# A hybrid decoder layer on eight cores: ten unread 512-column products in each of the sixteen halo units

## The chip, the cores and the metric

The kernel is one program that runs on all 8 cores of a Trainium2 chip (two dies of four cores). Each core computes half of the query rows of one sequence; the cores exchange nothing during the run. The metric is the device time of the slowest core, in microseconds (us).

## What is computed

The reference is one decoder layer: adaLN conditioning, a mixer whose heads are partly stick-breaking attention and partly gated linear attention (GLA), an output projection with a LayerNorm, and a convolutional GLU with a second LayerNorm. The part that the change sits in is the stick-breaking attention:

```python
def one_block(args):
    qi, i = args
    z = jnp.einsum('bhqd,bhkd->bhqk', qi, kf) * scale
    causal = key_pos[None, :] < q_pos[:, None]
    log_beta = jax.nn.log_sigmoid(z)
    log_one_minus = jnp.where(causal, jax.nn.log_sigmoid(-z), 0.0)
    tail = lax.cumsum(log_one_minus, axis=3, reverse=True) - log_one_minus
    w = jnp.where(causal, jnp.exp(log_beta + tail), 0.0)
    return jnp.einsum('bhqk,bhkd->bhqd', w, vf)
...
h = x * (1.0 + scale_f) + shift_f
conv = sum(gp[:, i:i + S, :] * conv_w[i] for i in range(CONV_WIDTH)) + conv_b
```

The convolution is causal and three wide, so the first rows of each 128-row block need the last two rows of the block before, which belong to the other core of the sequence. The kernel computes these 32 rows (two for each of 16 blocks) on both cores. They are the halo.

## The kernel before

A program in Python, `make_plan`, writes one list of steps, `PL.items`, and each engine's program walks that list and issues its own share of each step. So the order is fixed by the list, and each engine works strictly in it. Two kinds of entries alternate: attention iterations (`("I", n)`), and up to a few other steps behind each.

**The attention iteration.** A unit is one pair of heads, 512 queries (fewer near the diagonal) and 128 keys. In iteration n TensorE does `z(n+2)` (scores, two products), `av(n)` (weights times values, eight products of 65 columns) and `neg(n+1)` (the sum over later keys, two products). ScalarE does in its iteration n the exponential of unit n+1 (tile ES), the second exponential of unit n (tile WT) and the logarithm of unit n+1 (tile SP). TensorE's `z(n+2)` waits for WT of unit n, and `neg(n+1)` for SP of unit n+1. So TensorE and ScalarE hand work to and fro.

**The halo units.** After all GLA work is done (`sw`), sixteen halo units run between the attention iterations 154 to 182, beside the first output projection (steps `dT`, `dO`, `dS`, `dR`, `dN`). Halo unit u covers 256 keys for 8 heads and 32 rows:

- `hz(u)`, TensorE: 8 products of 64 columns (scores, L1068) and two of 256 columns that add the mask (L760), into bank 6
- `he(u)`, ScalarE: exponential and logarithm, which wait for `hz(u)`
- `hn(u)`, TensorE: three products of 256 columns (L760) into the same bank
- `hw(u)`, ScalarE: exponential, which then frees bank 6
- `hv(u)`, TensorE: sixteen products of 65 columns on 32 of the array's columns (L756), into bank 7, which it shares with `dT` and `dO`; VectorE reads the result

`halo_and_first_out` lists them as the groups [`hv(u-1)`, `hz(u)`, `he(u)`], [a step of the output projection], [`hn(u)`, `hw(u)`], [another step]. In the list that results, one iteration mostly holds a `hv`/`hz`/`he` place and the next one a `hn`/`hw` place: that is so for `hz(3)` to `hz(14)`. Three iterations hold both (`hn(u-1)`, `hw(u-1)`, `hv(u-1)`, `hz(u)`, `he(u)` in a row), for u = 1, 2 and 15. `hz(0)` and `hv(15)` stand alone.

Almost all TensorE work goes through two helpers, `mm` (line 756) and `more` (line 760, a product that adds to what a bank holds); all of ScalarE's activations have the line 1176. The tiles of the halo units lie in ARENA, so their rows read ARENA<-PP, PP being the PSUM banks. The change leaves the numbers alone by which `make_plan` decides how many groups stand behind an iteration (`step_weight`).

Of the kernel before, what the change touches and what calls it, by code (L numbers as in the profile page):

```python
# [527 lines left out]
def build_program():  # L528
# [45 lines left out]
    KT = KTS[:, :].rearrange("p (h n) -> p h n", h=4)  # L574
# [36 lines left out]
    IDB = CBF[:, B_ID:B_ID + 128]  # L611
# [142 lines left out]
    def tensor_program(e):  # L754
        def mm(out, lhsT, rhs, start, stop):
            return e.matmul(out, lhsT=lhsT, rhs=rhs, start=start, stop=stop)  # L756

        def more(out, lhsT, rhs):

            return e.matmul(out, lhsT=lhsT, rhs=rhs, start=False, stop=True, skip_group_check=True)  # L760

        def bank_free(key):
            b, k = B[key], K[key]
            if k > 0:
                e.wait_ge(free[b], k)
            return PB[b]
# [289 lines left out]
                i.then_inc(sm["fdc"], 1)  # L1056


        def hz(u):
            key = ("hz", u)  # L1060
            if u == 0:
                e.wait_ge(sm["ld_hm"], 16)
            bank = bank_free(key)
            for k2 in range(2):
                kb = 2 * u + k2
                for hp in range(4):
                    c0 = k2 * 256 + hp * 64
                    e.matmul(bank[:, c0:c0 + 64], lhsT=KT[:, hp, kb * 128:(kb + 1) * 128], rhs=QTHZ[:, hp, :],  # L1068
                             start=k2 == 0 and hp == 0, stop=True, skip_group_check=True)
            for k2 in range(2):  # L1070
                kb = 2 * u + k2
                i = more(bank[:, k2 * 256:(k2 + 1) * 256].rearrange("p (h q) -> p h q", h=8), IDB,
                         HMB[:, kb, :].unsqueeze(1).to_broadcast([P, 8, 32]))
            i.then_inc(full[B[key]], 1)
# [8 lines left out]
        def hv(u):  # L1083
            key = ("hv", u)
            hzk = ("hz", u)
            e.wait_ge(free[B[hzk]], K[hzk] + 1)
            bank = bank_free(key)
            for h in range(8):
                a, x = h % 4, h // 4
                for k2 in range(2):  # L1090
                    c0 = k2 * 256 + h * 32
                    i = mm(bank[32 * a:32 * a + 32, x * 65:(x + 1) * 65], WTH[:, c0:c0 + 32], VA[:, 2 * u + k2, h, :],
                           k2 == 0, k2 == 1)
            i.then_inc(full[B[key]], 1)
# [30 lines left out]
        for pos, (kind, arg) in enumerate(PL.items):  # L1125
# [16 lines left out]
            elif k in GLA_JOBS:  # L1142
                gla(k, arg[1])
            elif k == "mg":
                mg(arg[1])
            elif k == "dT":
                dT(*arg[1:])
            elif k == "dO":
                dO(*arg[1:])
            elif k == "dX":  # L1150
                dX(*arg[1:])
            elif k == "eG":
                eG(*arg[1:])
            elif k == "eU":
                eU(*arg[1:])
            elif k == "fD":
                fD(*arg[1:])
            elif k == "hz":
                hz(arg[1])
            elif k == "hn":  # L1160
                hn(arg[1])
            elif k == "hv":
                hv(arg[1])
            elif k == "hT":
                hT()
            elif k == "hO":
                hO(arg[1])
            elif k == "hX":
                hX()
            elif k == "hG":  # L1170
                hG(arg[1])
# [1048 lines left out]
    with nc.Block() as block:  # L2220
        @block.tensor
        def _(e):
            tensor_program(e)

        @block.scalar
        def _(e):
            scalar_program(e)

        @block.vector
        def _(e):  # L2230
            vector_program(e)

        @block.gpsimd
        def _(e):
            gpsimd_program(e)

        @block.sync
        def _(e):
            sync_program(e)
# [127 lines left out]
```

## Time and profile before

| | us |
|---|---|
| median of 3 runs | 2311.56 |
| the runs | 2308.06, 2311.56, 2350.71 |
| the profiled execution | 2318.51 |
| its span on the slowest core (core 0) | 2316.9 |
| spans of the eight cores | 2286.5 to 2316.9 |
| halo stage on core 0, from its first product to the attention unit behind its last | 1022.35 to 1217.78 |

All times below are microseconds from the start of the span on core 0. In a row of the order of time, the two numbers ahead of the engine are start and duration of the group of instructions, and the square bracket is the idle time ahead of it with what ended it. Products overlap in the array by about 0.17 us, so the distance between starts is a product's price, and not its duration.

### The profile page before, as it was taken

To read this page: it belongs to the slowest core of one execution; us is meant where nothing else is said; L and a number is where in the kernel's file an instruction comes from. 1 tells how busy PE (TensorE), PEld (TensorE's weight loads), DVE (VectorE), ACT (ScalarE), POOL (GpSimd) and SP (SyncE) were. 2 spreads that over 40 slices of the span, in tenths; PEclk is the share of its full clock that TensorE was granted. 3 is DMA by queue.
4 is the path that set the end of the run, shared out by engine and by line. 5 is a ranking of instruction groups with operands and counts; after the bars stand their busy time and mean duration, and the time that the engine had idled before them with its cause. 6 is when DMAs were issued, how large, how long until landed. Compare 5 with 4: busy or idle time off the path is not lost.

```text
span 2316.9 us, 34728 instructions; the slowest of 8 cores (2286.5 to 2316.9 us)
## 1 busy us (share of the span) xinstructions
PE 1534.9 (66%) x9156; PEld 731.3 (32%) x9320; DVE 1355.8 (59%) x2644; ACT 1081.6 (47%) x1557; POOL 684.8 (30%) x535
## 2 busy tenths in 40 slices
PE   1594768677867785535545777865787766964974
PEld 1242334334333333312222333322333323421431
DVE  4344666567667665533455887538688546814752
ACT  0043336535655475544554786745688611500330
POOL 1256537644323431000021222014211124314223
PEclk9896989778968896657766898977899977998998
DMA  8645534532544251040002665352122452564454
GB/s 216 148 94 152 115 80 101 152 84 57 128 135 98 57 132 46 12 132 10 3 1 38 128 129 127 103 167 76 42 78 76 119 181 94 138 185 150 120 147 143
DMA packets 134689, 242.78 MB, mean 105 GB/s; under 512 B 26131, under 2 KB 36164, under 8 KB 132454
## 3 DMA queue, kind: packets, MB, share of 16 engines
q1 hardware_dynamic: 115222, 203.45, 28.9%
q0 software_dynamic: 19280, 37.10, 10.5%
q8 instruction: 85, 1.39, 0.2%
q14 instruction: 102, 0.84, 0.1%
HBM read 245.45 MB, written 32.15 MB: 120 GB/s over the span
## 4 chain that ended last, share of the span: by engine, by line
PE 36%; DVE 27%; issue 15%; DMA 10%; ACT 7%; POOL 4%; DVEq 1%; SPq 1%; ACTq 0%; POOLq 0%
PE PP L756 30%; DVE ARENA L1367 6%; DVE OACC L1364 5%; DVE ARENA L1364 5%; DMA ARENA<-wd_s 5%; DVE ARENA L1361 5%; PE PP L760 4%; POOL ARENA L1878 3%; ACT ES L1176 2%; ACT WT L1176 2%; ACT ARENA L1176 2%; DMA ARENA<-xt 1%; DMA KT<-w_ada 1%; DVE ARENA L1370 1%; ACT SP L1176 1%
## 5 line engine op out<-in xcount | busy, mean ns | idle before, releaser
L756 PE MATMUL PP<-ARENA 128*128 128x512 bf16 (+5 forms) x4307 | 998.0, 382 | 263.4 <-DMA ARENA<-wd_s 67.3
L1878 POOL TENSOR_TENSOR ARENA<-ARENA 128x512 f32<-128x512 f32 (+3 forms) x286 | 442.0, 1548 | 1093.9 <-DVE ARENA L1361 575.1
L756 PEld LDWEIGHTS PP<-ARENA 128*128 128x128 bf16 (+2 forms) x4408 | 420.6, 103 | 813.9 <-issue 471.6
L1176 ACT ACTIVATE ES<-PP 128x1024 f32<-128x1024 f32 (+3 forms) x320 | 285.3, 892 | 373.5 <-PE PP L760 255.2
L1176 ACT ACTIVATE WT<-PP 128x1024 bf16<-128x1024 f32 (+3 forms) x320 | 285.3, 892 | 30.4 <-PE PP L760 29.9
L1176 ACT ACTIVATE SP<-ES 128x1024 bf16<-128x1024 f32 (+3 forms) x320 | 296.8, 928 | 0.7 <-issue 0.6
L756 PE MATMUL PP<-QT,KT 64*128 64x512 bf16 (+3 forms) x640 | 134.8, 400 | 229.7 <-ACT WT L1176 229.3
L1176 ACT ACTIVATE ARENA<-ARENA 128x512 f32<-128x512 f32 (+1 forms) x330 | 207.7, 629 | 159.6 <-DVE ARENA L1364 135.7
L1364 DVE TENSOR_TENSOR OACC<-OACC,FA 128x512 f32<-128x512 f32 (+3 forms) x304 | 226.2, 744 | 32.4 <-DVE FA L1361 1.1
L1361 DVE TENSOR_SCALAR FA<-PP 128x8 f32<-128x8 f32 (+3 forms) x304 | 49.4, 163 | 333.1 <-PE PP L756 329.6
L1364 DVE TENSOR_TENSOR OACC<-OACC,PP 128x512 f32<-128x512 f32 (+3 forms) x304 | 183.4, 603 | 32.0 <-DVE OACC L1364 0.5
L760 PE MATMUL PP<-SP,CBF 128*128 128x512 bf16 (+3 forms) x577 | 186.8, 401 | 18.4 <-ACT SP L1176 9.4
L756 PE MATMUL PP<-VA,WT 128*128 128x65 bf16 x2176 | 137.2, 208 | 76.1 <-DVE OACC L1364 75.1
L1176 ACT ACTIVATE ARENA<-PP 128x512 f32<-128x512 f32 (+4 forms) x129 | 56.6, 464 | 265.1 <-PE PP L756 158.8
L756 PEld LDWEIGHTS PP<-VA,WT 128*128 128x128 bf16 x2176 | 103.6, 107 | 137.3 <-issue 137.0
L756 PEld LDWEIGHTS PP<-QT,KT 64*128 64x128 bf16 x640 | 35.6, 95 | 352.0 <-issue 347.9
L1367 DVE SCALAR_TENSOR_TENSOR ARENA<-PP,SMALL,ARENA 128x508 f32<-128x508 f32 (+1 forms) x176 | 131.0, 744 | 19.5 <-DVE ARENA L1367 0.9
L1367 DVE SCALAR_TENSOR_TENSOR ARENA<-ARENA,PP 128x512 f32<-128x512 f32 (+1 forms) x66 | 43.5, 684 | 158.1 <-PE PP L756 147.9
L1176 ACT ACTIVATE DST<-DST 128x1 f32<-128x1 f32 x64 | 13.0, 203 | 246.1 <-DVE DST L1641 243.1
L756 PE MATMUL PP<-CF,ARENA 128*128 128x128 f32 (+2 forms) x320 | 62.1, 361 | 63.2 <-DVE ARENA L1367 47.7
L1939 POOL TENSOR_SCALAR ARENA<-ARENA,CACT 128x512 f32<-128x512 f32 x56 | 93.6, 1672 | 29.5 <-DMA ARENA<-w_ada 28.5
L1370 DVE COPY ARENA<-PP 128x512 f32<-128x512 f32 (+6 forms) x120 | 66.3, 552 | 49.1 <-PE PP L756 40.4
(99 smaller groups left out, 1229.4 us busy)
## 6 DMA issues: line engine op xcount, KB each, us to landing
ARENA<-wd_s SPq DMA_DIRECT2D x176, 256.0 KB, 3.2
ARENA<-xt SPq DMA_DIRECT2D x96, 256.0 KB, 4.0
ARENA<-wg_s SPq DMA_DIRECT2D x66, 256.0 KB, 2.7
ARENA<-wu_s SPq DMA_DIRECT2D x66, 256.0 KB, 2.7
ARENA<-w_ada SPq DMA_DIRECT2D x64, 256.0 KB, 3.2
ARENA<-wfm POOLq DMA_DIRECT2D x48, 256.0 KB, 4.8
ARENA<-wtm POOLq DMA_DIRECT2D x12, 1024.0 KB, 10.1
ARENA<-w_down SPq DMA_DIRECT2D x44, 256.0 KB, 3.4
```

The source lines that it names most:

```text
L756: return e.matmul(out, lhsT=lhsT, rhs=rhs, start=start, stop=stop)
L760: return e.matmul(out, lhsT=lhsT, rhs=rhs, start=False, stop=True, skip_group_check=True)
L1176: return e.activation(out=out, in_=in_, func=func, bias=bias, scale=scale)
L1361: return e.tensor_scalar(out=out, in0=in0, scalar1=s1, scalar2=s2, op0=op0, op1=op1)
L1364: return e.tensor_tensor(out=out, in0=in0, in1=in1, op=op)
L1367: return e.scalar_tensor_tensor(out=out, in0=in0, scalar=scalar, in1=in1, op0=op0, op1=op1)
L1370: return e.tensor_copy(out=out, in_=in_)
L1878: return e.tensor_tensor(out=out, in0=in0, in1=in1, op=op)
L1939: e.tensor_scalar(out=st, in0=st, scalar1=CACT[:, b:b + 1], scalar2=None, op0=ALU.mult, op1=ALU.bypass).then_inc(pp, 1)
```

## The change

A helper `spin(bank, n)` is added to TensorE's program. It issues n products of 512 columns, with the 128x128 identity as the stationary operand and the first 512 columns of KT as the moving one, into the given bank. `hz(u)` calls it for six products ahead of its own first one, behind its wait for the bank; `hv(u)` calls it for four, behind its two waits. Nobody reads what they write: the first real product of `hz` and of `hv` starts its bank anew. That is 16 x 10 = 160 products on each core. No other engine, no wait and no transfer changes.

```diff
+        def spin(bank, n):
+
+            for _ in range(n):
+                mm(bank[:, :], IDB, KT[:, 0, 0:512], True, True)
+
         def hz(u):
             key = ("hz", u)
             if u == 0:
                 e.wait_ge(sm["ld_hm"], 16)
             bank = bank_free(key)
+            spin(bank, 6)
             for k2 in range(2):
                 kb = 2 * u + k2
                 for hp in range(4):
...
             e.wait_ge(free[B[hzk]], K[hzk] + 1)
             bank = bank_free(key)
+            spin(bank, 4)
             for h in range(8):
                 a, x = h % 4, h // 4
                 for k2 in range(2):
```

On TensorE's queue the place of `hv(0)` and `hz(1)` then reads as follows: the three products of `hn(0)`, the four new ones, `hv(0)`, the six new ones, `hz(1)` with its mask, and the scores of the next attention unit.

```order
 L760 MATMUL PP<-SP,CBF 128x512 x2
 L760 MATMUL PP<-ARENA,CBF 128x256 x3
+L756 MATMUL PP<-KT,CBF 128x512 x4
 L756 MATMUL PP<-VA,ARENA 32x65 x16
-L1068 MATMUL PP<-QTHZ,KT 128x64 x8
+L756 MATMUL PP<-KT,CBF 128x512 x6
+L1074 MATMUL PP<-QTHZ,KT 128x64 x8
 L760 MATMUL PP<-ARENA,CBF 128x256 x2
 L756 MATMUL PP<-QT,KT 128x512 x2
```

Ten products now stand between `hn(0)` and the scores of the next unit; the real ones keep their order.

## Rows read from the trace of the kernel before

**Rows 1.** The page: the span, and the chain that ended last by engine

```profile
span 2316.9 us, 34728 instructions; the slowest of 8 cores (2286.5 to 2316.9 us)
PE 36%; DVE 27%; issue 15%; DMA 10%; ACT 7%; POOL 4%; DVEq 1%; SPq 1%; ACTq 0%; POOLq 0%
```

**Rows 2.** Stretches, TensorE alone: length, busy time, granted clock, DMA share, GB/s

```profile
core 0: us, PE busy (x), PEclk, DMA share, GB/s
1022.00:1049.00 27.00, 12.39 (x114) 0.50 0.57 194
1022.00:1218.00 196.00, 99.13 (x879) 0.67 0.09 30
1218.00:1280.00 62.00, 33.06 (x215) 0.68 0.22 40
2200.00:2240.00 40.00, 35.59 (x157) 0.97 0.45 133
```

**Rows 3.** Waits of ScalarE in the halo stage: total, times, longest

```profile
ACT ARENA L1176 <- PE PP L760: 106.3, 32, 17.3
```

**Rows 4.** Order of time, a hv/hz place at the low clock

```profile
1118.23 0.61 PE L756 MATMUL PP<-QT,KT 64*128 64x512 bf16 x2 [2.72 <-ACT WT L1176]
...
1119.20 1.04 PE L760 MATMUL PP<-SP,CBF 128*128 128x512 bf16 x2
...
1120.18 0.42 PE L756 MATMUL PP<-VA,ARENA 128*32 128x65 bf16 x16
...
1120.53 0.61 PE L1068 MATMUL PP<-QTHZ,KT 128*128 128x64 bf16 x8
...
1120.95 0.56 PE L760 MATMUL PP<-ARENA,CBF 128*128 128x256 bf16 x2
...
1121.67 0.60 ACT L1176 ACTIVATE ARENA<-PP 128x512 f32<-128x512 f32 x1 [2.64 <-PE PP L760]
...
1125.01 0.61 PE L756 MATMUL PP<-QT,KT 64*128 64x512 bf16 x2 [3.50 <-ACT WT L1176]
```

**Rows 5.** Order of time, a hv/hz place at the high clock

```profile
1132.43 0.39 PE L756 MATMUL PP<-QT,KT 64*128 64x512 bf16 x2 [2.72 <-ACT WT L1176]
...
1134.39 0.38 PE L760 MATMUL PP<-ARENA,CBF 128*128 128x256 bf16 x2
...
1138.27 0.53 PE L756 MATMUL PP<-QT,KT 64*128 64x512 bf16 x2 [3.50 <-ACT WT L1176]
```

**Rows 6.** Order of time: weight loads of 512-column products (dO), and 133 products

```profile
1127.26 0.15 PEld L756 LDWEIGHTS PP<-ARENA 128*128 128x128 bf16 x1 [0.28 <-issue]
1127.68 0.15 PEld L756 LDWEIGHTS PP<-ARENA 128*128 128x128 bf16 x1 [0.28 <-issue]
...
2199.74 29.30 PE L756 MATMUL PP<-ARENA 128*128 128x512 bf16 x133
```

**Rows 7.** Single microseconds of TensorE, columns as in rows 2

```profile
1114.00:1115.00 1.00, 1.00 (x5) 0.75 0.00 0
1121.00:1122.00 1.00, 0.52 (x5) 0.83 0.06 16
1124.00:1125.00 1.00, 0.00 (x0) 0.87 0.00 0
1138.00:1139.00 1.00, 0.73 (x8) 0.70 0.00 0
1141.00:1142.00 1.00, 0.72 (x4) 0.59 0.00 0
```

**Rows 8.** Order of time, TensorE: hz(0), hv(0), hv(15) and behind it

```profile
1022.35 0.59 PE L1068 MATMUL PP<-QTHZ,KT 128*128 128x64 bf16 x8 [14.96 <-DMA ARENA<-hmask]
...
1030.35 0.42 PE L756 MATMUL PP<-VA,ARENA 128*32 128x65 bf16 x16 [0.94 <-ACT ARENA L1176]
...
1216.06 0.42 PE L756 MATMUL PP<-VA,ARENA 128*32 128x65 bf16 x16 [1.00 <-ACT ARENA L1176]
...
1217.78 0.61 PE L756 MATMUL PP<-QT,KT 64*128 64x512 bf16 x2 [1.30 <-ACT WT L1176]
```

**Rows 9.** Order of time, TensorE: the burst that began ahead of 1114

```profile
1110.34 0.61 PE L756 MATMUL PP<-QT,KT 64*128 64x512 bf16 x2 [2.86 <-ACT WT L1176]
```

## The prediction

> **What bounds the kernel now.** I read the page first, then the stretches, then the waits of the halo stage, and last its order of time. The page says that TensorE holds the largest part of the chain that ended last, 36% of a span of 2316.9 us, with VectorE at 27% [rows 1]. That is an average over unlike stages, so the stage of the change has to be read by itself. The halo stage lasts from 1022.35 to 1217.78 on core 0, some 195 us. TensorE is busy for 99.13 of 196 us there, and its granted clock is 0.67 on average [rows 2]. The clock has two levels, 0.50 (1.2 GHz) and 1.00 (2.4 GHz), so it stood at the high one for a third of the stage.
>
> A TensorE that is half idle need not be off the path. The question is who waits for it. ScalarE waits in this stage 32 times, 106.3 us in all, for a product of L760, which is the end of `hz` or of `hn` [rows 3]. And the order of time shows TensorE waiting in turn for ScalarE: in one `hv`/`hz` place it issues scores, values, sums, `hv(u-1)`, `hz(u)` and the mask without a hole from 1118.23 to 1121.5, ScalarE starts 0.16 us later, at 1121.67, and the next scores can go only at 1125.01, after 3.50 us of idle TensorE [rows 4]. The two engines work one after the other, and the period of such a place, 6.78 us, is the sum of both. Whatever is put on TensorE ahead of the mask's product moves ScalarE's start, and with it everything behind: both engines work in a fixed order, so nothing else can slip into the hole.
>
> **What the change adds, place by place.** 160 products, no wait, no transfer, nothing moved. They stand ahead of `hv(u-1)` and `hz(u)`, and so on the path. The only candidate for cover is a wait of TensorE that already stands behind them. The 3.50 us do not count, since that wait begins only when `hz` has ended.
>
> The price of one product is the distance between starts. At the low clock, two loads of the output projection's products stand at 1127.26 and 1127.68, 0.42 us apart, which I take as 0.427 since 512 columns at 1.2 GHz are that [rows 6]. In the dense stretch late in the kernel, where the clock is 0.97, 133 such products take 29.30 us, 0.22 each [rows 2, 6]. The ten products of a place therefore cost between 2.2 and 4.27 us, and the whole of the 160 between 35 and 68 us, before any cover and before anything that a faster clock gives back. Each of the projection's products loads other weights than the one before, and these prices hold for it, so the repeated load of the identity adds nothing.
>
> Where between the ends? It depends on when the clock rises. Three rises show it. The burst that began at 1118.23 saw it in the microsecond 1121 to 1122, whose mean of 0.83 puts the rise at 1121.3, 3.1 us into the burst. The one that began at 1138.27 saw it at 1141.8 (mean 0.59), 3.5 us in. The one that began at 1110.34 saw it at 1114.5 (mean 0.75), 4.2 us in [rows 4, 5, 7, 9]. Today the rise comes about when the place's work is over, and the high clock is spent on waiting.
>
> *The twelve ordinary places,* `hz(3)` to `hz(14)`. The first four new products begin 1.95 us into the burst (1118.23 to 1120.18, rows 4). A rise at 3.1 us leaves 2.7 of the ten at the low clock: 2.7 x 0.427 + 7.3 x 0.22 = 2.8 us. A rise at 4.2 us leaves 4.5: 1.9 + 1.2 = 3.1 us. The real products behind the rise become cheaper. At the low clock the stretch from the sums' start to ScalarE's start takes 2.47 us (1119.20 to 1121.67); from `hz` on, 1.14 us of it. The same place at the high clock is 5.84 us long instead of 6.78 [rows 4, 5], and about 0.4 us of these 0.94 lie in `hz` and the mask. So a place that begins at the low clock pays some 2.5 us net. A place that begins at the high clock pays 2.2. A place whose clock falls soon after its start, or rises late, pays 3 to 4. I take 2.55 for the mean: 12 x 2.55 = 30.6 us.
>
> *The three doubled places,* `hz(1)`, `hz(2)` and `hz(15)`. Ahead of `hv` TensorE waits 0.94 us for `hw` [rows 8], so the burst is broken, and the clock stays at 0.50 throughout 1022 to 1049 [rows 2]. Counting a rise 3.1 to 4.2 us from `hv`'s four products on, 7 to 8 of the ten go at the low clock: 7.7 x 0.427 + 2.3 x 0.22 = 3.8, less 0.4, is 3.4 us. Three of them: 10.2 us.
>
> *The two ends.* `hz(0)` waits for the mask's transfer and has TensorE idle for 14.96 us ahead of it [rows 8]; its six products stand behind that wait and not inside it, at the low clock: 6 x 0.427 = 2.6 us. The four of `hv(15)` have real cover: behind `hv(15)` TensorE waits 1.30 us for ScalarE [rows 8]. They cost 1.71 - 1.30 = 0.4 us. Without that cover it would be 1.7.
>
> *What the iteration behind gains.* Today the clock is back at 0.50 after each wait of 3.50 us: it fell at 1124.9, just ahead of 1125.01, and at 1138.4, just behind 1138.27 [rows 4, 5, 7]. With a burst that goes on for one to two and a half microseconds after the rise, it should outlast the wait more often. The next iteration holds up to eight projection products, two of sums and three of `hn`, worth about 1.2 us if the clock stays. I give this to a third of the twelve: -4 us. The ends of this term are 0 and about -14.
>
> The sum is 30.6 + 10.2 + 2.6 + 0.4 - 4 = 39.8 us, say +40. The stage goes from 195 to about 235 us. Behind it the list continues as before, 40 us later, with no wait there that the delay could fill, since all later work of all engines hangs on the same list. The profiled execution of 2318.51 us would become 2358. It lies 7 us above the median of the runs; against the median the forecast is 2311.56 + 40 = **2352 us**, +1.7%.
>
> A rule of the Trainium skill speaks for more. First the row: in the dense stretch 2200 to 2240, with the same program on all eight cores, the granted clock is 0.97 [rows 2]. The page "TensorE: Matmul & The Clock Gate" (Part 1) states that a peak-current limiter takes a die to 13/16 of the clock once three of its cores run dense matmuls. By that rule each of the roughly hundred high-clock products would cost 0.26 instead of 0.22 us, and the sum would be 4 us more.
>
> **The rivals.**
>
> *The clock never rises in the places.* In favour: it stayed at 0.50 for 27 us at the stage's start, though TensorE was busy for 12.39 of them [rows 2]. Against: in the ordinary places it rises already without the new products [rows 7]. Then 156 x 0.427 + 0.4 = 67 us, no gain, 2378 us, +2.9%, slower by over 2%. It decides if bursts of 7 us do not raise it where bursts of 3.3 us do.
>
> *The high clock stays through the whole stage and pays for itself; not slower.* The added products would have to keep it up across the 3.50 us waits. TensorE's busy time of 99.13 us at a mean clock of 0.67 is some 66 us at the low level [rows 2], so at most 33 us come back; the sums' wait for ScalarE keeps part of it, and I take 26. The cost is 156 x 0.22 = 34 us. Net +8, and +1 with the full 33. Stretches behind, now at 0.68 from 1218 to 1280 [rows 2], could give a few more. So 2312 to 2320 us, no change that can be measured. For it: the clock rises in bursts of this kind. Against: it has so far fallen after each 3.50 us wait, and these waits stay. It decides from the point where nearly every scores product behind such a wait finds the high clock.
>
> *The limiter.* Three or more cores of each die are in this stage together, and their products would run at 13/16 of the high clock. A granted clock of 0.8 inside the bursts would show it. The time would be 2311.56 + 44 = 2356 us. The rows speak against it (0.97 in a denser stretch). The page is the one named above.
>
> *The products cost nothing.* They might run beside ScalarE's work. This needs them to be issued during the 3.50 us wait, but their queue is strictly ordered and `he` waits for what stands behind them. 2312 us.
>
> **How the numbers follow.** The forecast's case 0.78, with its own range from 2342 to 2364 (the places' 2.2 to 3.2 us, the gain behind them from 0 to -14). All at the low clock 0.06, clock kept up 0.11, limiter 0.03, nothing 0.02. The range reaches to 2332 and to 2374: below it lie most of the kept-clock and nothing cases, above it the low-clock case. A difference of 2% is 46 us here, and that is about what a measurement of this kernel can tell from no change. Over it lies the low-clock case with 0.06, about a fourth of the forecast's case and half of the limiter's, together 0.27. Faster by over 2% is 0.01: no term can reach -46 us.
>
> **What the profile of the changed kernel would show.** A group of 156 to 160 products PP<-KT,CBF of 128x512 on L756, with 40 to 50 us of distance between starts in all. ScalarE's wait for L760 up from 106 to about 145 us in the stage. The stage's length at about 235 us, its granted clock at 0.75 to 0.8, and its DMA idle as now. In an ordinary place the clock rises during the first four or the following six products. The time from the mask to the next scores stays at 3.5 us. I am wrong if the stage's clock stays at 0.67 or below (cost towards 60 us), or if it goes over 0.9 and the scores behind each wait start at the high clock (cost under 20 us), or if the delay does not arrive at the end of the kernel because a later stage had slack.

## The result, and the profile after

The changed kernel took 2359.73 us in the median of 9 runs, against 2311.42 us for the kernel before in the runs beside it. The ratio is 1.0204, with a 95% interval from 1.0176 to 1.0232: slower by 2.0%, some 47 us; whether by more or less than 2% the interval leaves open. Three of the nine runs and two of the ten beside them fell into a slower state that most kernels here show in some runs, and the ratio goes by the others alone (means 2357.9 and 2310.7 us), as do all ratios below. The profiled execution has a span of 2368.4 us on core 0 (51.5 more than before); the mean span of the eight cores went from 2299.0 to 2341.7 us, by 42.7.

The page after, its span and its chain by engine, answers to [rows 1]:

```profile
span 2368.4 us, 35044 instructions; the slowest of 8 cores (2327.3 to 2368.4 us)
PE 37%; DVE 26%; issue 14%; DMA 9%; ACT 7%; POOL 3%; SPq 2%; DVEq 1%; ACTq 0%; POOLq 0%
```

Hardly anything in it says what happened: TensorE's share of the chain rises by one point. The stretches of TensorE on core 0 say more (length, busy time, granted clock, DMA share, GB/s). They answer to [rows 2]; the first is the whole halo stage, from its first unread product to the scores behind `hv(15)`, the second its start, the third what follows it:

```profile
1030.84:1278.01 247.17, 149.86 (x1033) 0.72 0.07 25
1030.80:1057.00 26.20, 16.63 (x102) 0.57 0.55 202
1278.00:1340.00 62.00, 32.09 (x216) 0.72 0.22 40
```

The stage grew from 195.4 to 247.2 us on core 0, as much as the kernel. What stands ahead of the stage and behind it kept its length on the mean of the cores: 1016.6 us before and 1016.1 now ahead of the stage, 1085.8 and 1085.6 behind it. So the whole difference is made inside the stage, and no later stage takes any of it back. (Core 0 alone came to the stage 8.5 us later than before and had 8.7 us less behind it.)

ScalarE's waits in the stage answer to [rows 3] (total, times, longest), read over 1022 to 1270:

```profile
ACT ARENA L1183 <- PE PP L760: 152.4, 31, 16.6
```

They were 106.3 us. The extra 46 us are TensorE's new work ahead of ScalarE's start.

Now the place that answers to [rows 4], `hv(7)` and `hz(8)`, in the order of time of TensorE on core 0:

```profile
1151.51 0.39 PE L756 MATMUL PP<-QT,KT 64*128 64x512 bf16 x2 [2.72 <-ACT WT L1183]
...
1153.22 1.91 PE L756 MATMUL PP<-KT,CBF 128*128 128x512 bf16 x4
1155.06 0.42 PE L756 MATMUL PP<-VA,ARENA 128*32 128x65 bf16 x16
1155.42 1.71 PE L756 MATMUL PP<-KT,CBF 128*128 128x512 bf16 x6
1156.96 0.40 PE L1074 MATMUL PP<-QTHZ,KT 128*128 128x64 bf16 x8
...
1161.07 0.39 PE L756 MATMUL PP<-QT,KT 64*128 64x512 bf16 x2 [3.50 <-ACT WT L1183]
...
1162.66 3.08 PE L756 MATMUL PP<-ARENA 128*128 128x512 bf16 x7
1165.54 0.81 PE L760 MATMUL PP<-ARENA,CBF 128*128 128x256 bf16 x3
1169.07 0.39 PE L756 MATMUL PP<-QT,KT 64*128 64x512 bf16 x2 [2.73 <-ACT WT L1183]
```

The four products stand from 1153.22 to 1155.06, 0.46 us each (low clock), the six from 1155.42 to 1156.96, 0.26 each (mostly high). The place is 9.56 us long, from scores to scores; it was 6.78. The wait for ScalarE is 3.50 us, unchanged to the hundredth. The single microseconds of the same stretch, columns as in [rows 7] (0.50 is the low level throughout, 1.00 the high one):

```profile
1152.00:1153.00 1.00, 0.47 (x9) 0.76 0.00 0
1153.00:1154.00 1.00, 1.00 (x3) 0.50 0.00 0
1155.00:1156.00 1.00, 1.00 (x19) 0.53 0.00 0
1156.00:1157.00 1.00, 1.00 (x8) 1.00 0.00 0
1161.00:1162.00 1.00, 0.74 (x10) 1.00 0.00 0
1162.00:1163.00 1.00, 0.93 (x4) 0.88 0.00 0
1163.00:1164.00 1.00, 1.00 (x4) 0.50 0.00 0
1166.00:1167.00 1.00, 0.35 (x2) 0.91 0.00 0
```

The clock rises at 1155.9, in the middle of the ten. It now outlasts the wait of 3.50 us, so the next scores, at 1161.07, find it high. But it falls at 1162.8, and the projection's products behind run at the low clock to their end. In the kernel before, the corresponding group began at the low clock and saw the rise in its midst, at 1128.2:

```profile
1126.83 2.55 PE L756 MATMUL PP<-ARENA 128*128 128x512 bf16 x8
```

```profile
1128.00:1129.00 1.00, 1.00 (x5) 0.92 0.00 0
```

So this `hn` place, whose first scores now find the high clock, became longer and not shorter: 8.00 us (1161.07 to 1169.07) for 7.42 (1125.01 to 1132.43, rows 4 and 5). The price is in the groups of the output projection's 512-column products on core 0, first in the kernel before (1022 to 1218), then after (1015 to 1275), there beside the unread ones; the numbers behind the bar are busy time and mean ns of one:

```profile
L756 PE MATMUL PP<-ARENA 128*128 128x512 bf16 x61 | 21.7, 515 | 0.7 <-issue 0.7
```

```profile
L756 PE MATMUL PP<-KT,CBF 128*128 128x512 bf16 x149 | 54.0, 509 | 19.6 <-DMA ARENA<-hmask 11.7 <-ACT ARENA L1183 3.4 <-DVE ARENA L1374 2.0
L756 PE MATMUL PP<-ARENA 128*128 128x512 bf16 x61 | 26.3, 605 | 0.5 <-issue 0.4
```

On core 0 the projection's products became longer, 605 instead of 515 ns. On core 1 they became shorter than on any core before, where they took 515 to 558 ns:

```profile
L756 PE MATMUL PP<-ARENA 128*128 128x512 bf16 x64 | 21.2, 491 | 0.0
```

The cores fall into two sets. On cores 1, 3, 5 and 6 these products take 484 to 492 ns and the stage 234.8 to 236.9 us; on cores 0, 2, 4 and 7 they take 572 to 605 ns and the stage 242.6 to 247.2 us. On the mean of the cores the products did not change (538 ns before, 537 after).

### The profile page after: what moved, and what is told of

Its sections match the earlier page's. It is cut to its first block, busy times and chain, and to the rows that moved or that the text cites. A ratio compares the mean times of both kernels' runs of the same rounds, so it can differ in the third digit from the quotient of the medians.

```text
span 2368.4 us, 35044 instructions; the slowest of 8 cores (2327.3 to 2368.4 us)
## 1 busy us (share of the span) xinstructions
PE 1583.1 (67%) x9312; PEld 748.1 (32%) x9480; DVE 1348.9 (57%) x2644; ACT 1081.4 (46%) x1557; POOL 684.4 (29%) x535
## 4 chain that ended last, share of the span: by engine, by line
PE 37%; DVE 26%; issue 14%; DMA 9%; ACT 7%; POOL 3%; SPq 2%; DVEq 1%; ACTq 0%; POOLq 0%
PE PP L756 31%; DVE ARENA L1374 5%; DVE OACC L1371 5%; DVE ARENA L1371 5%; DVE ARENA L1368 5%; PE PP L760 4%; DMA ARENA<-wd_s 4%; POOL ARENA L1885 3%; ACT ES L1183 2%; ACT WT L1183 2%; ACT ARENA L1183 2%; ACT SP L1183 1%; DMA VA<-w_ada 1%; DVE ARENA L1377 1%; DMA ARENA<-w_out 1%
## 5 line engine op out<-in xcount | busy, mean ns | idle before, releaser
L1371 DVE TENSOR_TENSOR OACC<-OACC,FA 128x512 f32<-128x512 f32 (+3 forms) x304 | 220.2, 724 | 32.5 <-DVE FA L1368 1.1
L760 PE MATMUL PP<-SP,CBF 128*128 128x512 bf16 (+3 forms) x581 | 187.8, 401 | 19.0 <-ACT SP L1183 12.4
L1183 ACT ACTIVATE DST<-DST 128x1 f32<-128x1 f32 x64 | 13.0, 203 | 245.6 <-DVE DST L1648 242.6
```

The costliest lines, as they stand in the source:

```text
L1183: return e.activation(out=out, in_=in_, func=func, bias=bias, scale=scale)
L1371: return e.tensor_tensor(out=out, in0=in0, in1=in1, op=op)
```

## The experiments

All stage lengths below are means of the eight cores' profiles, taken from the first product of the stage (unread or not) to the scores behind `hv(15)`. "hz places" are the twelve ordinary iterations with `hv` and `hz`, "hn places" the twelve with `hn`; the rest are the three doubled iterations, `hz(0)` and the end. Clock is the mean granted clock of the stage. In every row but that of e4_waits the interval of the ratio leaves out 1; only e1_double is surely more than 2% away from the kernel before.

| kernel | unread products | ratio of times (95%) | stage | hz places | hn places | rest | clock |
|---|---|---|---|---|---|---|---|
| before | 0 | 1 | 196.6 | 83.1 | 77.8 | 35.7 | 0.65 |
| the change | 160 ahead | 1.0204 (1.0176 to 1.0232) | 240.0 | 114.9 | 75.4 | 49.7 | 0.75 |
| e1_double | 320 ahead | 1.0372 (1.0329 to 1.0414) | 280.3 | 141.1 | 79.0 | 60.2 | 0.75 |
| e2_six | 96 ahead | 1.0162 (1.0111 to 1.0214) | 231.8 | 107.9 | 78.1 | 45.7 | 0.67 |
| e3_four | 64 ahead | 1.0101 (1.0071 to 1.0131) | 221.6 | 100.2 | 79.8 | 41.7 | 0.66 |
| e7_narrow | 160 ahead, 64 columns | 1.0038 (1.0021 to 1.0056) | 205.0 | 89.0 | 78.1 | 37.9 | 0.64 |
| e4_waits | 108 in waits | 0.9991 (0.9965 to 1.0017) | 193.7 | 88.1 | 71.2 | 34.4 | 0.81 |
| e5_waits | 92 in waits | 0.9956 (0.9940 to 0.9971) | 186.9 | 78.4 | 73.8 | 34.7 | 0.80 |
| e9_waits47 | 128 in waits | 0.9965 (0.9950 to 0.9980) | 187.3 | 77.4 | 74.2 | 35.6 | 0.82 |
| e6_waits7 | 161 in waits | 0.9938 (0.9922 to 0.9953) | 184.8 | 82.1 | 69.2 | 33.5 | 0.86 |
| e8_both | 160 ahead and 161 in waits | 1.0066 (1.0038 to 1.0094) | 218.1 | 100.3 | 72.0 | 45.9 | 0.89 |

### More and fewer of them on the path

**Twice as many.**

```diff
-            spin(bank, 6)
+            spin(bank, 12)
...
-            spin(bank, 4)
+            spin(bank, 8)
```

> Twenty unread products in each unit instead of ten: twelve ahead of hz, eight ahead of hv, 320 in all. Theory A (mine): all stand on the path; the burst itself raises the clock within 3 to 4 us of its start, so the second ten go at the high clock, 0.22 us each. 156 more exposed products cost 34 us on top of the 48 measured for the change, together +82 us over the kernel before, about 2394 us. Rival B (one price per product, wherever it stands; 48/156 = 0.31 us): twice the change, +96 us, about 2408 us. Rival C (products all at the low clock, some of the loss bought back elsewhere): the second half at 0.43 us, +115 us, about 2426 us. The granted clock of the stage should be 0.8 or more under A, and not above the 0.72 of the change's under C.

Measured: 2401.82 us, ratio 1.0372, some +86 us; the stage grew by 83.7 us over the kernel before and by 40.3 over the change. Theory A's total of +82 lies inside the interval (1.0329 to 1.0414, +76 to +96 us), B's +96 at its edge, C's +115 outside. The second ten cost 40.3 / 156 = 0.26 us each, where A had 0.22 and B 0.31: the total alone does not decide between A and B. Twelve ordinary hz places took 26.2 us more for 120 products, 0.22 each; the other 14 us are in the doubled places and in the hn places, which went from 75.4 to 79.0. The granted clock stayed at 0.75, as in the change; A's sign of 0.8 was missed. A place on core 1 shows the late products at the high clock:

```profile
1168.17 2.43 PE L756 MATMUL PP<-KT,CBF 128*128 128x512 bf16 x8
...
1170.78 2.76 PE L756 MATMUL PP<-KT,CBF 128*128 128x512 bf16 x12
```

The eight ahead of `hv` take 2.4 us with the rise in their midst. The twelve ahead of `hz` take 2.76 us less the last one's overlap, 0.22 each.

**Each half alone.** First without the line `spin(bank, 4)` in `hv`, then without `spin(bank, 6)` in `hz`:

```diff
-            spin(bank, 4)
```

> Only the six products ahead of hz, 96 in all. Theory A: their first two to four are at the low clock, the rest high, 2.0 us less 0.4 us given back in hz in each of 15 places, 2.6 us at hz(0): +27 us, about 2338 us. Rival B: 96 x 0.31 = +30 us. Rival C: 96 x 0.427 = +41 us. This run and the one with four together say whether the two halves of the change add up to it (48 us).

```diff
-            spin(bank, 6)
```

> Only the four products ahead of hv, 64 in all. Theory A: mostly at the low clock, 1.6 us a place, but the rise comes while hv and hz run, which gives back 0.5 us: 15 x 1.1 + 0.4 = +17 us, about 2328 us. Rival B: 60 x 0.31 = +19 us. Rival C: 60 x 0.427 = +26 us.

Measured for the six: ratio 1.0162, +37 us, stage +35.2. For the four: ratio 1.0101, +23 us, stage +25.0. By the stage theory A's sizes, +27 and +17, were too low in both, though they lie just inside the intervals of the ratios (+26 to +49 and +16 to +30 us). The four alone cost what rival C has for products that all run at the low clock (+26), and the six lie between B's +30 and C's +41. And the halves do not add up: 35.2 + 25.0 = 60.2 us of stage, where the two together cost 43.4. The groups of the unread products on core 1 of the two runs, the six first, point to why (number, busy time, mean ns of one):

```profile
L756 PE MATMUL PP<-KT,CBF 128*128 128x512 bf16 x96 | 38.9, 569 | 11.1 <-DMA ARENA<-hmask 11.1
```

```profile
L756 PE MATMUL PP<-KT,CBF 128*128 128x512 bf16 x64 | 27.2, 572 | 7.1 <-ACT ARENA L1182 4.1 <-DVE ARENA L1373 2.0 <-DVE ARENA L1376 1.0
```

A single product lasts 569 and 572 ns in these, 509 in the change (core 0, above; 486 on core 1) and, on core 1 of the doubled one, 457:

```profile
L756 PE MATMUL PP<-KT,CBF 128*128 128x512 bf16 x320 | 95.3, 457 | 18.4 <-DMA ARENA<-hmask 11.0 <-ACT ARENA L1183 3.9 <-DVE ARENA L1374 2.0
```

The fewer products were added, the larger is the part of them at the low clock, and with four or six a place the stage's clock, 0.66 and 0.67, is hardly above the 0.65 of before. So the average price of a product on the path falls with their number: 0.42 us with four a place (25.0 / 60), 0.37 with six (35.2 / 96), 0.28 with ten (43.4 / 156), 0.27 with twenty (83.7 / 312). The products of `hv(15)` are left out of these counts, as they were in the forecast, since a wait behind them covers most of them.

**The same number, an eighth of the width.**

```diff
-                mm(bank[:, :], IDB, KT[:, 0, 0:512], True, True)
+                mm(bank[:, 0:64], IDB, KT[:, 0, 0:64], True, True)
```

> The change with products of 64 columns instead of 512, at the same places and in the same number. Theory A (the price is the columns' time on the path): the products of hz stand 0.053 us apart at the low clock, 160 x 0.053 = 8.5 us, and such short work does not raise the clock: +8 us, ratio 1.003 to 1.005. Rival F (a part of the change's cost is per product, whatever its width, or comes of writing the bank ahead of its job): +20 us or more, ratio 1.009 or more.

Measured: ratio 1.0038 (1.0021 to 1.0056), +9 us; stage +8.4; clock 0.64. Theory A's +8 fits and F's +20 lies outside. The cost of the change is the time of its columns and not the number of products, nor that a bank is written ahead of its job (here in an eighth of its width).

### The same products in the waits

**Four behind hz and four behind hn.** `spin` is taken out of both places and put behind the last real product of `hz(1)` to `hz(15)` and of `hn(3)` to `hn(14)`. It writes bank 7, once that has been read:

```diff
-        def spin(bank, n):
-
-            for _ in range(n):
-                mm(bank[:, :], IDB, KT[:, 0, 0:512], True, True)
+        def spin(step, n):
+            at = PL.pos[step]
+            used = [K[key] for key in B if B[key] == 7 and PL.pos[key if key in PL.pos else KEY_STEP[key]] < at]
+            e.wait_ge(free[7], max(used) + 1)
+            for _ in range(n):
+                mm(PB[7][:, :], IDB, KT[:, 0, 0:512], True, True)
...
             i.then_inc(full[B[key]], 1)
+            if u > 0:
+                spin(key, 4)
...
             more(bank[:, 256:512], NEGU, SPH[:, 256:512]).then_inc(sm["hn"], 1)
+            if u > 2 and u < 15:
+                spin(("hn", u), 4)
```

> No product ahead of hv or hz. Instead four of the same products stand behind the mask of hz(1) to hz(15), and four behind hn(3) to hn(14), 108 in all, in bank 7 once everything written to it is read: in the waits of 3.5 and 2.7 us that TensorE has there for ScalarE. Theory A (only what stands ahead of ScalarE's start costs anything): the products themselves cost 0 to 8 us (places with short units, where the wait is under 2.5 us, and waits for bank 7), and they may keep the clock up over the wait, which gives back up to 20 us: between -15 and +8 us against the kernel before, 2296 to 2320 us. Rival D (unread products cost time wherever they stand, by contention or by what they do to the clock): 108 x 0.22 to 0.31 = +24 to +33 us, 2335 us or more.

Measured: ratio 0.9991 (0.9965 to 1.0017), -8 to +4 us, within theory A's range of -15 to +8, and D's +24 us is out. The table shows two effects that cancel. The hn places became 6.6 us shorter (77.8 to 71.2), in a stage whose clock went from 0.65 to 0.81. The hz places became 5.0 us longer. Where they come from stands in the order of time of core 7, behind `hz(8)`, whose iteration holds `dN`:

```profile
1155.17 0.38 PE L760 MATMUL PP<-ARENA,CBF 128*128 128x256 bf16 x2
1160.12 1.86 PE L756 MATMUL PP<-KT,CBF 128*128 128x512 bf16 x4 [4.58 <-DVE ARENA L1376]
1161.92 0.60 PE L756 MATMUL PP<-QT,KT 64*128 64x512 bf16 x2
```

VectorE frees bank 7 only 4.58 us after the mask there. The four products start where the scores should have stood, and the scores follow 1.8 us later.

**Without the four late places.**

```diff
-            if u > 0:
+            if u > 0 and u not in (8, 11, 13, 14):
                 spin(key, 4)
```

> The run in the waits again (four products behind the mask of hz, four behind hn), without the ones behind hz(8), hz(11), hz(13) and hz(14), where bank 7 came free so late that they pushed the next scores back by 0.7 to 2.3 us (6.7 us in all). 92 products. Theory A: these 6.7 us come back; the clock falls again in those four waits, which costs 1 to 3 us: -6 to -9 us against the kernel before, ratio 0.996 to 0.998. Rival: what the stage wins does not arrive at the end, or the four waits were also what kept the clock up: ratio 0.999 to 1.001 as in the run before.

Measured: ratio 0.9956 (0.9940 to 0.9971), 2303.98 us, a little better than theory A's 0.996 to 0.998; the rival's 0.999 is out. The hz places fell from 88.1 to 78.4 us, more than the 6.7 expected, and the hn places gave back 2.6. The win of the stage, 9.7 us, arrives at the end.

**Seven in each wait.** As many unread products as the change has, 161:

```diff
-                spin(key, 4)
+                spin(key, 7)
...
-                spin(("hn", u), 4)
+                spin(("hn", u), 7)
```

> As the run before (four places left out), with seven products in each wait instead of four, 161 in all, as many as the change has. Theory A: at the high clock seven take 1.5 us and fit behind the 0.7 us wait for bank 7 (TensorE idled 1.0 to 1.3 us behind the four), at the low clock they take 3.0 us and overrun the wait by 0.5 to 1 us in a few places; the clock stays up more often. Between -12 and +5 us against the kernel before, ratio 0.995 to 1.002, though it issues as many unread products as the change, at +48. Rival D (unread products cost time wherever they stand): 161 x 0.22 = +35 us or more, ratio 1.015.

Measured: 2297.97 us, ratio 0.9938 (0.9922 to 0.9953), at the lower edge of theory A's 0.995 to 1.002; D's 1.015 is out. This is the fastest kernel of the study, 14 us below the kernel before, with the same number of unread products by which the change lost 47 us. An `hn` wait and the `hz` place behind it, core 0:

```profile
1131.97 0.49 PE L760 MATMUL PP<-ARENA,CBF 128*128 128x256 bf16 x3
1133.15 1.67 PE L756 MATMUL PP<-KT,CBF 128*128 128x512 bf16 x7 [0.68 <-DVE ARENA L1379]
1135.19 0.39 PE L756 MATMUL PP<-QT,KT 64*128 64x512 bf16 x2 [0.37 <-ACT WT L1188]
...
1137.15 0.38 PE L760 MATMUL PP<-ARENA,CBF 128*128 128x256 bf16 x2
1141.03 0.61 PE L756 MATMUL PP<-QT,KT 64*128 64x512 bf16 x2 [3.50 <-ACT WT L1188]
...
1142.84 3.62 PE L756 MATMUL PP<-ARENA 128*128 128x512 bf16 x8
```

The seven end inside the wait, the scores go when ScalarE is done, and the hz place from 1135.19 to 1141.03 takes the 5.84 us of the high clock [rows 5]. Behind `hz(8)`, one of the four places left out, the wait is empty and the next eight projection products run at the low clock again (3.62 us). The stage's clock went from 0.65 to 0.86.

**Four behind hz, seven behind hn.**

```diff
-                spin(key, 7)
+                spin(key, 4)
```

> Filled waits again: seven products behind hn, but four instead of seven behind hz, whose wait for bank 7 is longer (1.3 to 2.1 us), so that seven at the low clock overran it (the ordinary hz places of the last kernel were 82.1 us in all, those with four 78.4). 128 products. Theory A: the hz places come back to 79 us while the hn places stay near 69 to 71 us: 1 to 4 us better than with seven in both, ratio 0.992 to 0.9935. Rival: the three more behind hz were what kept the clock up for the hn places, which then go back to 73 us: ratio 0.9945 to 0.996.

Measured: ratio 0.9965 (0.9950 to 0.9980), 2305.09 us. Theory A's 0.992 to 0.9935 is out, and the rival's 0.9945 to 0.996 lies partly in the interval. The places bear the rival out: those of hz shortened from 82.1 to 77.4 us, but those of hn went back from 69.2 to 74.2, and the clock from 0.86 to 0.82. So the three further products behind `hz` lengthen their own places by 4.7 us and save 5.0 in the hn places and 2.1 in the rest. That they do so by keeping the clock up fits the two clocks; it was not traced place by place.

**The change and the filled waits together.** The kernel with seven in each wait, and besides it the six and the four of the change:

```diff
             bank = bank_free(key)
+            ahead(bank, 6)
...
             bank = bank_free(key)
+            ahead(bank, 4)
```

> The change as it is (six ahead of hz, four ahead of hv) and besides it the seven products in each wait of the run before: 321 unread products. Theory A (the ten's price is set by the clock level that a burst finds, and products in the waits cost nothing and keep it up): the ten now cost little over 0.22 us each, 156 x 0.22 = 34 us, on top of the kernel with the waits filled (2298 us): 2332 to 2340 us, that is 20 to 28 us less than the change alone (2360), though it issues twice as many products. Rival B (a fixed price of 0.28 to 0.31 us for a product on the path): 2298 + 44 to 48 = 2342 to 2346 us. Rival D (cost wherever they stand): 2395 us or more. The stage's granted clock should be over 0.85 and the ten products' distance near 0.22 us.

Measured: 2327.39 us, ratio 1.0066 (1.0038 to 1.0094): 32 us faster than the change alone, with twice its unread products. Over the kernel with filled waits it costs 29 us of time and 33.3 us of stage, 0.21 us a product, a little less than the 34 us of theory A; B's 44 and D are out. A hz place of it on core 1:

```profile
1164.65 0.39 PE L756 MATMUL PP<-QT,KT 64*128 64x512 bf16 x2 [0.37 <-ACT WT L1194]
...
1166.02 1.02 PE L756 MATMUL PP<-KT,CBF 128*128 128x512 bf16 x4
1166.98 0.32 PE L756 MATMUL PP<-VA,ARENA 128*32 128x65 bf16 x16
1167.23 1.47 PE L756 MATMUL PP<-KT,CBF 128*128 128x512 bf16 x6
...
1172.64 0.39 PE L756 MATMUL PP<-QT,KT 64*128 64x512 bf16 x2 [3.49 <-ACT WT L1194]
```

All ten run at the high clock, and the place is 7.99 us long: the 5.84 us of the high clock [rows 5] and 2.15 us for ten products. So where the bursts find the high clock, the ten of every place cost 33.3 us of stage; in the change, where they find either level, they cost 43.4.

## Why the prediction came out as it did

The forecast was +40 us and 2352 us, the measurement +47 (41 to 54 by the interval) and 2359.73 us. The time lies inside the range. The mechanism was the forecast one, with one exception: the gain behind the places came about in another way than the prediction says. The sum of 39.8 us was 3.6 us short of the stage's 43.4 on the mean of the cores, and 7 short of the whole. Point by point:

- **Everything ahead of ScalarE's start is exposed.** Right. The 3.50 us wait kept its length in the change, ScalarE waited 46 us longer for L760 (forecast: about 39), and the mean span of the cores grew by 42.7 us where the stage grew by 43.4. e4_waits and e6_waits7 show the other side: the same products behind ScalarE's start cost nothing or less.
- **No slack behind the stage.** Right: 1085.8 and 1085.6 us behind it.
- **The twelve ordinary places, 30.6 us.** Measured 114.9 - 83.1 = 31.8 us on the mean of the cores, 34.8 on core 0 (82.1 to 116.9).
- **The doubled places and the two ends, 13.2 us.** Measured 49.7 - 35.7 = 14.0, on core 0 15.4.
- **The gain behind, -4 us.** This is the step that was mis-sized, and in both of its factors. The clock outlasted the wait behind `hz` not in a third of the twelve places (four) but in 8.4 of them on the mean of the cores, where it had in 1.9 before; of the stage's 29 scores starts, 15.0 found it high, where 6.6 did before. Yet the hn places gained only 2.4 us, some 0.4 for each further place whose scores found the high clock, and not the 1.2 counted "if the clock stays". It did not stay: behind the place shown it fell at 1162.8, 1.7 us into the next burst, and the projection's products lost the rise that they used to have in their midst. By core the gain was 4.3 to 5.3 us on cores 1, 3, 5 and 6, close to the forecast, and between a gain of 1.3 and a loss of 1.5 us on the other four.
- **The rest of the +47.** The stage accounts for 43.4 us; the profiled executions before and after differ by 42.7 in the mean of their cores. The slowest core of the profiled execution lost 51.5, but that is no rule: its cores lie 41.1 us apart, and in the other five executions that the ratio goes by 18.3 to 25.5. Those of the kernel before, beside the experiments, lie 25.6 to 26.9 apart on average. So the spread of the cores did not grow, and the forecast lacked no term for it. Over these six executions the mean of the cores' spans is 2344.2 us, against 2295.9 to 2297.7 before. Where the remaining 4 us of the 47 lie, which the stage of the profiled execution does not show, stays open.
- **The signs I named.** Stage at 235 us: 240.0 on the mean, 247.2 on core 0. Clock 0.75 to 0.8: 0.75 on the mean, 0.72 on core 0. Distance of the unread products, 40 to 50 us in all: with 486 ns for each of the 160 on core 1, less the overlap of 0.17 us, an estimate of 51.
- **Readings.** The mean of 0.87 in the microsecond from 1124 puts the fall of the clock at 1124.7, not 1124.9; nothing in the sum hangs on it. The bounds named for the places and the gain give 2337 to 2363 us when they are put together, where the prediction has 2342 to 2364.
- **The rivals.** The clock never rises: refuted by the rise at 1155.9 and by the price of the second ten (0.26 us). The clock stays up and pays for itself: not in the change, where 0.75 was reached. It takes filled waits to come near it (0.86 to 0.89), and even then the ten ahead cost their 33 us of stage. Its gain of up to 33 us was an upper end: e6_waits7, with the waits filled and nothing on the path, won 11.8 us of stage. The products cost nothing: refuted by the +47 us. The limiter: in e8_both the ten products of a place take 0.22 us each on core 1, in a stage of mean clock 0.89 that the other cores run at about the same time; that is the price of the full high level. That its 2356 us lie nearer to the measured time than the forecast's 2352 is luck.

The page "TensorE: Matmul & The Clock Gate" of the Trainium skill (Part 1) states that a peak-current limiter takes a die to 13/16 of the clock once three of its cores run dense matmuls. By that rule ten products would have taken an estimated 2.6 us in the last place shown, and they took 2.15; this stage does not show it.

## What to carry to other kernels

Unread products that are to keep TensorE's clock up belong behind the instruction that the other engine waits for, inside TensorE's own wait, and into a bank that is free by then; ahead of it each one is a delay of its full width. Judge such a place by the iteration behind it too: a higher clock at its start is worth something only if it lasts to the wide products. And before a spread between the cores of one profiled execution is made a cause, look at the spans of the other executions: here the cores lay 41.1 us apart in one execution of six.

## What the runs showed of the hardware that was not expected

- The price of a 512-column product on the path fell with the length of the burst that it made, from 0.42 us (four a place) to 0.28 (ten) and 0.27 (twenty); two halves apart cost 60.2 us of stage and together 43.4.
- Adding 161 products in the waits to the changed kernel made it 32 us faster (2359.73 to 2327.39 us).
- In the profiled execution of the change, eight cores with the same program fell into two sets of stage length, 234.8 to 236.9 and 242.6 to 247.2 us; before they lay within 2.1 us of each other. It is no matter of longer bursts as such: with twice as many products on the path they lay within 2.5 us again (279.1 to 281.6 in e1_double), with the waits filled within 2.8 us (183.0 to 185.8 in e6_waits7). Whether other executions of the change fall apart in the same way was not looked at.
- In the changed kernel an `hn` place whose scores found the high clock could be longer than the same place that had found the low one: 8.00 for 7.42 us.
